# Gate and up products of a streamed MoE: 256 adjacent columns per matmul, both matrices in one loop over k

### What does this kernel compute?

```python
def expert_block(args):
    xb, e = args
    hb = jax.nn.silu(xb @ w_gate[e]) * (xb @ w_up[e])   # (rows, 1024) @ (1024, 512)
    return hb @ w_down[e]                               # (rows, 512) @ (512, 1024)
...
y = out_rows[dest] * gw_s[:, None].astype(x.dtype)
return jax.ops.segment_sum(y, tok_s, num_segments=n)
```

### What does the change do?

Gate and up now use column halves of 256 adjacent columns. One loop over k does four matmuls: gate columns 0 to 255 and 256 to 511 go to partition groups 0 and 1, up's two halves to groups 2 and 3, all in one bank. Both matrices must have landed before the first matmul. SiLU and the product work on 64 partitions x 256 columns, the product reading the up half from partitions 64 to 127. The flip is two matmuls with the identity, one for even and one for odd hidden columns, so that hidden index 256q+2p+j stands in partition p. The down matrix is laid out to match: each partition gets two pieces of 8 KB, 1 MB apart in HBM, where it had one of 16 KB. `share_rows` uses other banks.

```diff
@@ -176,7 +176,9 @@
         states = [state1, state1, state2[:, :, :]]
 
         xg = zf[:, 0:1024].rearrange("p (k s) -> p k s", s=QUAD * BLK)
-        sg, hid, hidT = [[zf[:, o + 128 * u:o + 128 * u + 128] for u in range(2)] for o in (1024, 1536, 2048)]
+        sg = [zf[0:2 * BLK, 1024 + 256 * u:1280 + 256 * u] for u in range(2)]
+        hid = [zf[0:2 * BLK, 1536 + 256 * u:1792 + 256 * u].rearrange("p (s j) -> p s j", j=2) for u in range(2)]
+        hidT = [zf[:, 2048 + 128 * u:2176 + 128 * u].rearrange("p (j q s) -> p j q s", j=2, q=2) for u in range(2)]
         ys = zf[:, 2304:3328]
         oh = [zf[:, 4352 + 384 * k:4736 + 384 * k].rearrange("p (t s) -> p t s", s=QUAD * BLK) for k in range(2)]
         route = gain
@@ -960,17 +962,20 @@
 
                 def gate_up(u, b):
 
-                    for s, used in ((0, "gate_used"), (1, "up_used")):
-                        w = matrix(u, b, s).rearrange("p (k n c) -> p k c n", k=KT, c=4)
-                        if u == 0 and s == 0:
-                            pe.wait_ge(m["xg_dve"], b + 1)
-                        for k in range(KT):
-                            if u == 0 and s == 0 and k == 4:
-                                pe.wait_ge(m["xg_act"], b + 1)
-                            for c in range(4):
-                                ins = mm(banks[2 * (1 - s) + u % 2][BLK * c:BLK * c + BLK, 0:P], xg[:, k, BLK * u:BLK * u + BLK],
-                                         w[:, k, c, :], k == 0, k == KT - 1)
-                        ins.then_inc(m[used], 1)
+                    w = [matrix(u, b, s).rearrange("p (k n) -> p k n", k=KT) for s in range(2)]
+                    if u == 0:
+                        pe.wait_ge(m["xg_dve"], b + 1)
+                    bank = banks[2 + u % 2]
+                    for k in range(KT):
+                        if u == 0 and k == 4:
+                            pe.wait_ge(m["xg_act"], b + 1)
+                        for s, used in ((0, "gate_used"), (1, "up_used")):
+                            for q in range(2):
+                                c = 2 * s + q
+                                ins = mm(bank[BLK * c:BLK * c + BLK, 0:256], xg[:, k, BLK * u:BLK * u + BLK],
+                                         w[s][:, k, 256 * q:256 * q + 256], k == 0, k == KT - 1)
+                                if k == KT - 1 and q == 1:
+                                    ins.then_inc(m[used], 1)
 
                 def flip_hidden(u, b):
 
@@ -978,20 +983,24 @@
                     pe.wait_ge(m["hidden"], i + 1)
                     if u == 0:
                         pe.wait_ge(m["added"], SCATTERS * b + SCATTERS)
-                    flip(banks[4][:, 0:P], hid[u % 2], P).then_inc(m["flipped"], 1)
+                    for j in range(2):
+                        last = mm(banks[4][:, 2 * BLK * j:2 * BLK * j + 2 * BLK], hid[u % 2][:, :, j],
+                                  ident[:2 * BLK, :2 * BLK])
+                    last.then_inc(m["flipped"], 1)
 
                 def down(u, b):
 
                     pe.wait_ge(m["hiddenT"], 4 * b + u + 1)
-                    w = matrix(u, b, 2).rearrange("p (j n) -> p j n", j=4)
+                    w = matrix(u, b, 2).rearrange("p (q j n) -> p q j n", q=2, j=2)
                     if u >= 2:
                         pe.wait_ge(m["y_dve"], 4 * b + u - 1)
                         pe.wait_ge(m["y_act"], 4 * b + u - 1)
                     bank = banks[5 + u % 2]
-                    for j in range(4):
-                        for c in range(4):
-                            last = mm(bank[BLK * c:BLK * c + BLK, 0:256], hidT[u % 2][:, BLK * j:BLK * j + BLK],
-                                      w[:, j, 256 * c:256 * c + 256], j == 0, j == 3)
+                    for q in range(2):
+                        for j in range(2):
+                            for c in range(4):
+                                last = mm(bank[BLK * c:BLK * c + BLK, 0:256], hidT[u % 2][:, j, q, :],
+                                          w[:, q, j, 256 * c:256 * c + 256], q + j == 0, q + j == 2)
                     last.then_inc(m["down_used"], 1)
 
                 def scatter(b):
@@ -1012,7 +1021,7 @@
                 def share_rows():
 
                     for t in range(TILES):
-                        n, bank = N_TOK[t], banks[(4, 6, 7)[t]]
+                        n, bank = N_TOK[t], banks[(0, 1, 7)[t]]
                         E["rows_diag"].wait(pe)
                         E["rows_wide"].mark(mm(bank[:, 0:4 * n].rearrange("p (j n) -> p j n", j=4), ones[:n, :],
                                                diags[t][:n]))
@@ -1330,7 +1339,7 @@
                     for u in range(QUAD):
                         i = 4 * b + u
                         act.wait_ge(m["gate_used"], i + 3)
-                        nc.scalar.activation(sg[u % 2], banks[2 + u % 2][:, 0:P], ACT.Silu
+                        nc.scalar.activation(sg[u % 2], banks[2 + u % 2][0:2 * BLK, 0:256], ACT.Silu
                                              ).then_inc(m["silu"], 1)
                         act.wait_ge(m["down_used"], i + 3)
                         if u == 0:
@@ -2040,12 +2049,13 @@
                 def hidden(u, i):
                     dve.wait_ge(m["silu"], i + 1)
                     dve.wait_ge(m["up_used"], i + 3)
-                    v.tensor_tensor(hid[u % 2], sg[u % 2], banks[u % 2][:, 0:P], ALU.mult
-                                    ).then_inc(m["hidden"], 1)
+                    v.tensor_tensor(hid[u % 2].rearrange("p s j -> p (s j)"), sg[u % 2],
+                                    banks[2 + u % 2][2 * BLK:4 * BLK, 0:256], ALU.mult).then_inc(m["hidden"], 1)
 
                 def hidden_T(u, i):
                     dve.wait_ge(m["flipped"], i + 1)
-                    v.tensor_copy(hidT[u % 2], banks[4][:, 0:P]).then_inc(m["hiddenT"], 1)
+                    v.tensor_copy(hidT[u % 2].rearrange("p j q s -> p (j q s)"), banks[4][:, 0:4 * BLK]
+                                  ).then_inc(m["hiddenT"], 1)
 
                 def outputs(u, i):
                     dve.wait_ge(m["down_used"], i + 3)
@@ -2187,7 +2197,12 @@
 
                 name, _ = LOADS[s]
                 src = a[name][l, bass.ds(e, 1), :, :]
-                sp.dma_start(slots[k], src.rearrange("o (p k) n -> p (o k n)", p=P)).then_inc(moe[l]["w_in"][k], 16)
+                if s < 2:
+                    dst, src = slots[k], src.rearrange("o (p k) n -> p (o k n)", p=P)
+                else:
+                    dst = slots[k].rearrange("p (q m) -> p q m", q=2)
+                    src = src.rearrange("o (q p j) n -> p (o q) (j n)", q=2, j=2)
+                sp.dma_start(dst, src).then_inc(moe[l]["w_in"][k], 16)
 
             def experts(l):
                 m = moe[l]
```

### What does the profiler show before the change?

One profiled execution on the slowest core, in us unless ns is written; L12 is line 12 of the kernel. 1 busy time (PEld: TensorE's weight loads), 2 busy tenths in 40 slices (PEclk: granted clock), 3 DMA queues, 4 the chain that ended last, 5 costly groups with the idle time before them and its releaser, 6 DMA issues.

```text
span 1551.9 us, 35274 instructions
## 1 busy us (share of the span) xinstructions
PE 1329.1 (86%) x15536; PEld 882.3 (57%) x15536; DVE 499.5 (32%) x1282; ACT 245.6 (16%) x631; POOL 70.8 (5%) x107
## 2 busy tenths in 40 slices
PE   8998889998987887987899776989999898898795
PEld 6776655655654554554477455556656555455453
DVE  1033444522221221222345636552422132132132
ACT  2122213210010000000321411323101010010011
POOL 2000001100000000000200101110000000000000
PEclk8999899999999999999899878998999999999998
DMA  9743112999999999999543100047799999999996
GB/s 289 144 86 115 62 56 95 409 407 418 427 429 429 427 429 428 429 429 420 171 138 134 57 4 15 1 164 285 291 403 427 428 428 428 428 430 427 429 428 257
DMA packets 53002, 453.98 MB, mean 293 GB/s; under 512 B 5553, under 2 KB 6097, under 8 KB 28353
## 3 DMA queue, kind: packets, MB, share of 16 engines
q1 hardware_dynamic: 51024, 448.35, 71.7%
q0 software_dynamic: 1904, 4.58, 1.1%
HBM read 449.55 MB, written 3.35 MB: 292 GB/s over the span
## 4 chain that ended last, share of the span: by engine, by line
PE 68%; DMA 19%; DVE 8%; issue 3%; ACT 2%; POOL 0%; DVEq 0%; SPq 0%; ACTq 0%; POOLq 0%
PE bank L312 65%; DMA W<-in_moe_w_up 17%; PE bank L315 3%; DVE zT L2048 1%; DVE zT L2043 1%; DMA W<-in_conv_state 1%; DVE HN L1366 1%; DVE zT L2053 1%; DVE HN L1386 1%; DVE W L1366 0%; DVE TM L1366 0%; DMA X<-in_x_prompt 0%; DVE W L1386 0%; ACT TM L1107 0%; DVE X L1366 0%
## 5 line engine op out<-in xcount | busy, mean ns | idle before, releaser
L312 PE MATMUL bank<-W,zT 128*32 128x128 f32 (+2 forms) x10304 | 661.6, 404 | 92.2 <-DMA W<-in_moe_w_gate 33.3
L312 PEld LDWEIGHTS bank<-W,zT 128*32 128x32 f32 (+1 forms) x10304 | 389.8, 125 | 328.6 <-DMA W<-in_moe_w_gate 43.9
L312 PE MATMUL bank<-HT,W 128*128 128x294 f32 x896 | 230.0, 416 | 3.7 <-ACT zT L1112 2.8
L312 PEld LDWEIGHTS bank<-HT,W 128*128 128x128 f32 x896 | 170.7, 192 | 58.5 <-issue 4.0
L2043 DVE TENSOR_TENSOR zT<-zT,bank 128x128 f32<-128x128 f32 x64 | 18.4, 287 | 465.7 <-PE bank L312 465.7
L1339 ACT COPY zT<-bank 32x256 f32<-32x256 f32 x128 | 46.8, 365 | 448.4 <-PE bank L312 446.9
L2053 DVE COPY zT<-bank 32x256 f32<-32x256 f32 x128 | 53.4, 417 | 137.1 <-PE bank L312 135.1
L312 PE MATMUL bank<-zT,HN 128*128 128x128 f32 x768 | 91.1, 278 | 0.3 <-DVE zT L2000 0.3
L312 PEld LDWEIGHTS bank<-zT,HN 128*128 128x128 f32 x768 | 87.3, 192 | 6.8 <-issue 5.8
L312 PE MATMUL bank<-zT,HT 128*128 128x512 f32 (+1 forms) x256 | 67.9, 496 | 16.6 <-DVE zT L2053 16.6
L315 PE MATMUL bank<-const,zT 128*128 128x128 f32 (+3 forms) x204 | 41.3, 307 | 33.1 <-DVE zT L2043 27.9
(11 more groups left out here) (270 smaller groups left out, 940.8 us busy)
## 6 DMA issues: line engine op xcount, KB each, us to landing
W<-in_moe_w_down SPq DMA_DIRECT2D x64, 2048.0 KB, 23.4
W<-in_moe_w_gate SPq DMA_DIRECT2D x62, 2048.0 KB, 21.4
W<-in_moe_w_up SPq DMA_DIRECT2D x62, 2048.0 KB, 22.7
W<-in_ab_w_in SPq DMA_DIRECT2D x8, 2048.0 KB, 16.0
W<-in_c_w_in SPq DMA_DIRECT2D x8, 2048.0 KB, 16.8
W<-in_ab_w_out SPq DMA_DIRECT2D x2, 2048.0 KB, 7.9
TM<-in_moe_w_gate SPq DMA_DIRECT2D x2, 2048.0 KB, 20.0
zT<-in_moe_w_up SPq DMA_DIRECT2D x2, 2048.0 KB, 22.1
```

The lines of the kernel that those rows point to most:

```text
L312: return nc.tensor.matmul(out, lhsT, rhs, start=start, stop=stop)
```

### What were the times without the change?

| | |
|---|---|
| median of 3 runs | 1553.05 us (1549.05 to 1553.68) |
| profiled execution | 1553.68 us, span 1551.9 us, mean granted clock 0.955 |
| TensorE busy | 1329.1 us (86%) |
| DMA | 453.98 MB, mean 293 GB/s over the span |
| chain that ended last | PE 68%, DMA 19%, DVE 8%, issue 3%, ACT 2% |
| matmuls bank<-W,zT, 128*32 | 10304, 661.6 us busy; idle before them 92.2 us |
| SiLU, ACT, 128x128 | 278 ns each, x64 |
| gate times up, DVE, 128x128 | 287 ns each, x64 |
| copies of the down product, 32x256 | ACT 365 ns, DVE 417 ns each, x128 |

### What was expected?

The prediction took the weight DMA, not TensorE, to bound the expert phases. Minus 8 us for slots, plus 4 for two ends and 0 to 2 for packets were summed to minus 3 to minus 4: 1549.5 us, range 1543 to 1557.

### Did it help?

Slower: a run takes 0.51% more time than it did.

The changed kernel took 1561.78 us (median of 20 runs, 1553.93 to 1566.07); the kernel before, beside it, 1552.89 us. The ratio is 1.0051, 95% interval 1.0038 to 1.0064: slower by about 7.9 us (5.9 to 9.9).

The account below looks back on a forecast made before the run.

Parts of the forecast that it names:

- TensorE was not the bound: Both expert phases: weight DMA sets the time; some 240 us of TensorE work goes, nearly all off the path.
- earlier slots: Start of each phase, where TensorE frees slots late: lost DMA time regained, 5 us in second, about 3 in first.
- the price of the pieces: Down loads in both expert phases: packets of 8 KB in place of 16 KB cost 0 to 2 us.
- counter-case: 8 KB packets cost 3% of each down load, low clock lasts through whole experts: about 1561 us; chance of slower 0.12.
- the phase ends: After each phase's last up load: later gate and up, longer SiLU, product and flip, lower clock; plus 4 us for two.

### Why was the prediction wrong: the 8 KB pieces, priced at 0 to 2 us, cost over 6?

The prediction said 1549.5 us, 3 to 4 us faster, with a range of 1543 to 1557. The changed kernel took 1561.8 us, ratio 1.0051 (1.0038 to 1.0064), some 7.9 us slower.

**Main cause.** The weight stream sets the time in both expert phases, and the new down layout, two pieces of 8 KB for each partition in place of one of 16 KB, makes that stream slower: 426 GB/s in place of 429. With the down load alone put back to 16 KB pieces the changed kernel took 1552.3 us, a ratio of 1.0006 (0.9988 to 1.0024), so the slowdown was gone. With the 8 KB pieces alone put into the kernel before it took 1555.5 us, 1.0022 (1.0005 to 1.0039). The new form was timed with 8 and with 16 KB pieces three times, without unused products and with two counts of them; the 8 KB pieces cost 7.0, 6.8 and 6.5 us, each with some 3.5 us to either side. A smaller cost is TensorE's lower granted clock: unused products in its idle time gave back 2.5 and 4.0 us with 8 KB pieces and 2.3 and 3.6 us with 16 KB, of which only the 4.0 is clear of noise.

**Right: TensorE was not the bound.** The prediction said that about 240 us of gate and up work would go and nearly none of it would count. Gate and up of an expert fell from 7.7 to 3.66 us, TensorE's busy time only by 128 us, since the low clock stretched what was left (mean granted clock 0.882 against 0.955; gate and up of an expert 3.66 us at full clock, but 5.48 and 4.94 in the last two), and its wait for up grew to 151.8 us in total. An expert's period stayed that of three loads: the last two ups land 14.68 us apart before, 14.75 after.

**Right in kind, too large in size: earlier slots.** It counted minus 8 us, from DMA windows at 186, 415 and 418 GB/s. Those windows, at the starts of the two phases, did fill (375, 426 and 425 GB/s). With 16 KB pieces, where this gain can be seen alone, the stream took 433.6 us per phase in the mean of three profiled kernels (six phases), against 436.7 in the kernel before: 3.1 us a phase, 6.3 in all.

**Wrong, and the step that failed: the price of the pieces.** It counted 0 to 2 us for packets of 8 KB in place of 16 KB. In the three profiled kernels of the new form with 8 KB pieces the stream took 436.7 us per phase in the mean, against 433.6 with 16 KB: 3.1 us a phase, 6.3 in all. It cancels the gain above, and it agrees with the 6.5 to 7.0 us by the times. No saturated stretch of the profile before has 8 KB pieces, and the prediction gave them a small price as the likely case and the large one only as a counter-case. In the kernel before, the same pieces cost less by the traces (438.3 against 436.7, 1.6 us a phase), and by the times, 3.4 us. There the stream also waits for slots: at 320 to 420 us it moved 418 GB/s with either size of piece, where the new form moved 428 with 16 KB and 425 with 8 KB. That this wait takes up the rest of the price fits, but was not tested by itself. The Trainium skill, page "DMA: Bandwidth & Descriptors", section "Why small descriptors are slow (HBM only)", names a fixed overhead for each packet of a transfer; the direction agrees with these traces: 14.75 against 14.68 us for an expert, so 0.07 us for 128 more pieces. But the two pieces of a partition also lie 1 MB apart in HBM, where the one piece was contiguous, and no run separates the size of the pieces from their places.

**Right in kind, its size not settled: the phase ends.** It counted plus 4 us for two ends: up's landing now comes before both products, SiLU and the product are longer in 64x256 form (378 and 423 ns against 278 and 287), the flip is 0.68 us against 0.33, and the 256-column products feel the lower clock. The end from the last up's landing to the scatter took 7.97 us before and 9.98 in the changed kernel's profile, exactly that size. But the clock part is not the same in every profile. With the down load put back, the profiled run had ends of 12.66 and 12.67 us; it was the slowest of its twelve (1561.13 against a median of 1552.26). Over these four ends of the new form the mean is 11.3, 3.4 us more than before, so 6.7 for two. At full clock an end takes 8.69 us, so the shape itself costs 0.7 and the clock the rest, here 1.3 to 4.0 us at one end. The kernel before had 7.94 to 8.05 us in the four ends seen, with 16 and with 8 KB pieces: its 128-column products with a stride took 3.84 to 3.88 us also where the granted clock was 0.50. The Trainium skill, page "TensorE: Matmul & The Clock Gate", section "What's actually happening", says that the number of matmuls that run at the lower clock differs from run to run of one kernel; the ends of 9.98 and 12.67 us in two kernels with the same TensorE code agree with it, though each was profiled once and the loads came at other times in the two, so chance is not shown to be the reason.

**The sum.** The prediction's own terms, minus 8, plus 4 and 0 to 2, make minus 4 to minus 2, not the minus 3 to minus 4 that it gives. With only the price of the pieces set to 6.3 they make plus 2.3, still inside its range; the oversized gain and the ends bring the rest. By the traces minus 6.3, plus 6.3, plus 6.7 makes plus 6.7; measured was 7.9 (5.9 to 9.9). The 6.7 leans on the one slow profile; with the two ends of the changed kernel's own profile (plus 4.0) the sum is plus 4.0, and 3.9 us of the measured slowdown stay without a place. With 16 KB pieces the same sum gives plus 0.4; measured plus 0.9 (minus 1.9 to plus 3.7). With 16 KB pieces and unused products that keep the clock up in part of the idle time it gives minus 3.3 (ends of the four kernels with such products: mean 9.46 us); measured were 0.9991 (0.9975 to 1.0008) and 0.9983 (0.9968 to 0.9998), minus 1.4 and minus 2.6 us. With those products and 8 KB pieces it gives plus 3.0; measured were 1.0035 (1.0020 to 1.0051) and 1.0025 (1.0011 to 1.0040), plus 5.4 and plus 3.9 us. Each of these sums comes out below the time, by 0.5 to 2.4 us; a scatter at the lower clock, 1.7 us longer in two of the profiles, is not in them. The prediction's own counter-case, the 8 KB pieces at 3% of a down load with the low clock through whole experts, gave 1561 us and met the time, but its mechanism holds only in part: the pieces cost about 0.07 to 0.1 us of 4.9 (the 6.3 us over 64 down loads), 1.4 to 2%, and inside the phases the low clock cost nothing that the traces show: the stream took 436.4 us in the mean of two phases without the unused products, 437.2 and 436.5 with them.

**What stays open.** The share of the clock rests on few ends. With unused products in the idle time, 20 and 12 of them in each iteration, the changed kernel was at 1.0035 (1.0020 to 1.0051), with 26 and 18 at 1.0025 (1.0011 to 1.0040), against 1.0051 (1.0038 to 1.0064) without. The first difference, 2.5 us, is not clear of noise; the second, 4.0 us, is (1 to 7 by an estimate from the two intervals). So the low clock costs something, but the products run through both expert phases, and that the saving lies at the ends is read from the traces and not isolated. A run in which every end stayed at full clock was not had with 8 KB pieces. The mixers, which the change does not touch, also differ between profiled runs: an expert's first slot came free at 290.4 to 296.0 us in the eight profiles. Whether the idle phases ahead of it make the second mixer slower on average was not tested.

### What carries over to other kernels?

When a stage moves weights at the full DMA rate, first price what a change does to the transfers themselves: here 128 more pieces in each of the 64 down loads took back about the 6 us that halving all gate and up matmuls had gained. Take that price from a saturated stretch, as the distance between two landings, and multiply it by the number of loads. And when TensorE becomes quicker than its data, check its granted clock, which fell here from 0.955 to 0.882 in the mean: look at the last piece of work behind the last load, which is on the path, and time it at the lower clock.

### What did the runs show of the hardware that was not expected?

- Two pieces of 8 KB, 1 MB apart, in place of one of 16 KB in one of three loads took the saturated rate from 428 or 429 GB/s down to 426, while the DMA engines stood as busy as before (share 1.01 in both).
- 64 matmul instructions of 128 columns with a stride of 16 bytes took 3.84 to 3.88 us where the granted clock was 0.50 for most of the time, as at 1.00; 64 of 256 adjacent columns took 3.66 us at 1.00 and, at the phase ends, 4.92 to 6.57 us where the clock was 0.50 for a part. That the strided form was held by reading SBUF was not isolated here. The Trainium skill, page "SBUF — State Buffer", section "Door 1: The DMA port swizzle", says that SBUF has lines of 16 bytes and that each access which crosses to a new line pays a penalty; twice the columns in the same time without the stride agrees with it.
- Unused products put into the idle stretches kept the full clock through five of the eight phase ends where they were tried; in one more it fell later, in the down product, and in two it had fallen by the gate and up products, after 2.3 to 2.4 us of idle time. Idle time alone does not decide it: three ends with 2.3 to 2.4 us kept the full clock.
